# A decoder step's expert layer: V rows gathered per token and summed over partitions by TensorE, instead of gathered per slot and summed by TensorE and VectorE

## The chip, the cores and the metric

The kernel runs on one core of a Trainium2 chip. The metric is the device time of one execution in microseconds; lower is better. Engines are named as in the profile: PE is TensorE's matmul side, PEld its weight loads, DVE is VectorE, ACT ScalarE, POOL GpSimd and SP SyncE.

## The reference

A decoder layer for 1024 prompt tokens and 8 sample tokens, width 1024, all float32: a mixer (two recurrent branches and an output projection), then an expert layer, then a last RMSNorm. The change is in the last part, which the kernel does in its function `peer`:

```python
q = (xb @ wq).reshape(TOKEN_BLOCK, PEER_HEADS, 2, PEER_DQ // 2)     # 8 heads, two keys of 128
s = jnp.einsum('thcd,ckd->thck', q, subkeys)                        # 128 subkeys per side
sv, si = lax.top_k(s, PEER_TOPK)                                    # best 16 of each side
cand = (sv[:, :, 0, :, None] + sv[:, :, 1, None, :]).reshape(TOKEN_BLOCK, PEER_HEADS, -1)
...
top_v, top_pos = lax.top_k(cand, PEER_TOPK)                         # best 16 of the 256 sums
g = jax.nn.softmax(top_v.astype(jnp.float32), axis=-1).astype(xb.dtype)
u = u_tab[eidx]
a = jax.nn.gelu(jnp.einsum('td,thkd->thk', xb, u), approximate=False)
v = v_tab[eidx]
return jnp.einsum('thk,thkd->td', g * a, v)
```

So each token picks 8 x 16 = 128 experts (slots) out of 16384. For each it needs one row of U (1024 floats, 4 KB) for a dot product and one row of V (4 KB) for a weighted sum.

## The kernel before

The mixer runs first and leaves its result, not yet projected, in `mixT_d`. Then `peer` works on 8 tiles of 128 tokens (`CHUNKS`) and on the 8 sample tokens. Each engine has its own program; they meet through semaphores. All but the first tile, the last two and the ends run in loops (`Fori`).

Per tile: `out_proj` and `norm2` give the normed tokens h2; `transpose_h2`, `queries`, `transpose_q` and `score` (PE, with copies on ACT) give the scores of one head after another; `best_keys`, `best_sums` and `pick` (DVE) find the 16 experts of a head ("finding" below) and write them to `idx`, tokens on partitions. Finding works one tile ahead of the sums.

Gathers are indirect DMAs that POOL issues in its program order, one instruction per slot: 128 rows of 4 KB, one for each token of the tile, tokens on partitions. There are 8 x 128 for U and as many for V. `gather_u` goes to a ring of RU = 4 buffers, `gather_v` to one of RV = 8, and each waits until its buffer is free (line 1541 is the gather itself). In a step (one head: 16 slots) POOL first copies the head's indices with `stage` (line 1557), once for U of the next head and once for V of this one, and then alternates U of the next head and V of this head. So V runs one head, 16 slots, behind U.

U: DVE multiplies the gathered rows with h2 and sums (`dot_u`, line 1954), one instruction of 128x1024 per slot. After the 16 slots of a head ACT takes the gelu (line 1790) and DVE multiplies with the softmax weight (`weigh`).

V: the even slots are added by DVE (`add_v`, line 1970, 128x1024, into `vacc`). The odd slots go to PE: ACT scales the identity with the slot's weights (line 1799), and PE multiplies this 128x128 diagonal with the V rows, two halves of 512 columns, into the accumulators `acc` (line 1674). At the end of a tile PE adds `vacc` as well; ACT squares the sum (`squares`), DVE norms it (`final_norm`), and `start_acc` opens the next tile's accumulators with the residual. A float32 matmul of 512 columns stands in the trace as two records, so one slot on PE is four records of 128x512.

The sample's 8 tokens come after all tiles: SP spreads their h2, indices and weights over 128 partitions in 48 small DMAs (`spread_sample`), then 8 U and 8 V gathers follow, with stationaries of 8 columns on PE.

Of the kernel before, what the change touches and what calls it, by code (L numbers as in the profile page):

```python
# [6 lines left out]
U32 = mybir.dt.uint32  # L7
# [5 lines left out]
P = 128  # L13
# [1317 lines left out]
RV = 8  # L1331
RD = 8
PAIRS = PH // 2


def freed(count):


    return count + 10


def peer(nc, io, res):

    with ExitStack() as ctx:  # L1350
# [12 lines left out]
        g2 = sb("g2", [P, D])  # L1363
        fg = sb("fg", [P, D])
# [6 lines left out]
        hT = spare[:, (RV + 1) * D:(RV + 2) * D].rearrange("p (k t) -> p k t", k=KT)  # L1371
        qs = sb("qs", [P, 2 * DK])
        qT = sb("qT", [P, 2, P])
        ub = sb("ub", [P, RU, D])
        vacc = sb("vacc", [P, D])
        yt = sb("yt", [P, D])
        diag = sb("diag", [P, RD, P])
# [14 lines left out]
        idx_u = sb("idx_u", [P, 2, TOPK], U32)  # L1392
        idx_v = sb("idx_v", [P, 2, TOPK], U32)
        tvm = sb("tvm", [P, PH, TOPK])
        gsum = sb("gsum", [P, PH])
        g = sb("g", [P, 2, PH, TOPK])
        a = sb("a", [P, 2, TOPK])
        ga = sb("ga", [P, 2, TOPK])
        w = sb("w", [P, 2, TOPK])
# [13 lines left out]
        pqT = psum("pqT", [P, 512])  # L1413
# [23 lines left out]
        idx_done = sem("idx_done")  # L1437
        exp_done = sem("exp_done")
        g_done = sem("g_done")
        staged = sem("staged")  # L1440
# [3 lines left out]
        v_dve_used = sem("v_dve_used")  # L1444
        v_pe_used = sem("v_pe_used")
        gelu_done = sem("gelu_done")
        w_done = sem("w_done")
        diag_done = sem("diag_done")
        zeroed = sem("zeroed")
        residual_done = sem("residual_done")  # L1450
        acc_done = sem("acc_done")
# [11 lines left out]
        pool_mark = sem("pool_mark")  # L1463
        dve_mark = sem("dve_mark")
        sp_mark = sem("sp_mark")

        ident = res["ident"]
        block = ctx.enter_context(nc.Block())

        def tiles(eng, body):  # L1470

            with eng.Fori(0, CHUNKS // 2 - 1) as t:
                body(2 * t, 0, P, P)
                body(2 * t + 1, 1, P, P)
            body(CHUNKS - 2, 0, P, NS)
            body(CHUNKS - 1, 1, NS, None)

        @block.sync
        def _(sp):
            def load_tile(n, b, rows):  # L1480
                if rows == P:
                    sp.dma_start(x2[:, b, :], io["x_prompt"][bass.ds(n * P, P)]).then_inc(x_loaded, 16)
                    sp.dma_start(mT.rearrange("p k t -> p (k t)"),
                                 res["mixT_d"][bass.ds(n, 1)].rearrange("a p k t -> (a p) (k t)")).then_inc(mT_loaded, 16)
                else:
                    sp.dma_start(x2[0:NS, b, :], io["x_sample"]).then_inc(x_loaded, 16)

            load_tile(0, 0, P)
            for c in range(2):
                sp.dma_start(vb[:, c, 0:DK], io["peer_subkeys"][c]).then_inc(keys_loaded, 16)  # L1490
            sp.dma_start(g2[:], io["norm2_g"].partition_broadcast(P)).then_inc(params_loaded, 16)
            sp.dma_start(fg[:], io["final_g"].partition_broadcast(P)).then_inc(params_loaded, 16)
# [3 lines left out]

            sp.wait_ge(out_done, done(1))
            load_tile(1, 1, P)

            def spread_sample():  # L1500

                places = [slice(k * NS, (k + 1) * NS) for k in range(TOPK)]
                sp.wait_ge(h2_done, done(CHUNKS + 1))

                sp.wait_ge(out_done, done(CHUNKS))
                for to in places:
                    sp.dma_start(mT[to].rearrange("p k t -> p (k t)"), h2[0:NS, 0, :]).then_inc(rows_loaded, 16)
                sp.wait_ge(idx_done, done(CHUNKS * PH + PH))
                for k, to in enumerate(places):
                    sp.dma_start(idx_r[to, :], idx[0:NS, 0, :, k]).then_inc(places_loaded, 16)  # L1510
                sp.wait_ge(g_done, done(CHUNKS + 1))
                for k, to in enumerate(places):
                    sp.dma_start(g_r[to, :], g[0:NS, 0, :, k]).then_inc(rows_loaded, 16)

            def body(i, b, rows_next, rows_after):
                if rows_after is not None:

                    sp.wait_ge(residual_done, done(i + 1))
                    sp.sem_inc(sp_mark, 1)
                    sp.wait_ge(out_done, done(i + 2))  # L1520
                    sp.sem_inc(sp_mark, 1)
                    load_tile(i + 2, b, rows_after)
                else:
                    spread_sample()
                sp.wait_ge(y_done, done(i + 1))
                sp.sem_inc(sp_mark, 1)
                sp.dma_start(io["y_prompt"][bass.ds(i * P, P)], yt[:]).then_inc(y_stored, 16)

            tiles(sp, body)
            sp.wait_ge(y_done, done(CHUNKS + 1))  # L1530
            sp.dma_start(io["y_sample"], yt[0:NS, :]).then_inc(y_stored, 16)

            sp.wait_ge(y_stored, 16 * CHUNKS + 32)

        @block.gpsimd
        def _(pool):
            nc.gpsimd.iota(iota_i[:], [[1, TOPK]], base=0, channel_multiplier=0).then_inc(consts_done, 1)
            pool.sem_inc(staged, 2)
# [5 lines left out]
            def gather_u(dh, q, k):  # L1544

                pool.wait_ge(u_used, freed(dh * TOPK + k - RU + 1))
                pool.sem_inc(pool_mark, 1)
                gather(ub[:, k % RU, :], "peer_u", idx_u[:, q, k:k + 1], u_loaded[k % RU])
# [601 lines left out]
```

## Time and profile before

| | us |
|---|---|
| median of 3 runs | 5126.7 |
| the three runs | 5135.84, 5116.44, 5126.70 |
| span of the profiled execution (first to last instruction) | 5132.6 |
| mixer, in the span | 0 to about 1734 |
| `peer`: first tile's finding | about 1734 to 1895 |
| `peer`: alternating U and V gathers | 1895 to 5057 |
| `peer`: sample's tokens and end | 5057 to 5132.6 |

No time of the profiled execution is listed besides its span; the span lies inside the three runs, 5.9 us above their median. Busy shares over the whole span mix the mixer, in which POOL does next to nothing, with `peer`; they have to be read by stretch. Busy time of POOL is that of its instructions; the time between two of them, in which it dispatches the next, is not in it.

### The profile page before, as it was taken

To read this page: it belongs to the slowest core of one execution; us is meant where nothing else is said; L and a number is where in the kernel's file an instruction comes from. 1 tells how busy PE (TensorE), PEld (TensorE's weight loads), DVE (VectorE), ACT (ScalarE), POOL (GpSimd) and SP (SyncE) were. 2 spreads that over 40 slices of the span, in tenths; PEclk is the share of its full clock that TensorE was granted. 3 is DMA by queue.
4 is the path that set the end of the run, shared out by engine and by line. 5 is a ranking of instruction groups with operands and counts; after the bars stand their busy time and mean duration, and the time that the engine had idled before them with its cause. 6 is when DMAs were issued, how large, how long until landed. Compare 5 with 4: busy or idle time off the path is not lost.

```text
span 5132.6 us, 45374 instructions
## 1 busy us (share of the span) xinstructions
PE 3598.6 (70%) x9651; PEld 1762.3 (34%) x9651; DVE 3565.5 (69%) x8177; ACT 600.5 (12%) x1607; POOL 2475.1 (48%) x2248
## 2 busy tenths in 40 slices
PE   5799899899899646665666666665666656655665
PEld 3355355355355423232322323232232223222221
DVE  4357557556556487777787777778777777778775
ACT  2112122122122100010000000000001001000000
POOL 0000000000000047777777777777777777777774
PEclk7799999999899867777777777777777777777777
DMA  4210310310310359999999999999999999999996
GB/s 142 53 42 21 117 41 20 117 41 22 115 42 20 140 192 325 336 334 337 333 329 336 336 343 344 343 347 335 350 333 343 334 341 323 345 339 327 354 327 231
DMA packets 387545, 1212.76 MB, mean 236 GB/s; under 512 B 60792, under 2 KB 101296, under 8 KB 386392
## 3 DMA queue, kind: packets, MB, share of 16 engines
q0 software_dynamic: 308112, 1124.21, 60.6%
q1 hardware_dynamic: 79304, 87.29, 5.5%
q14 instruction: 103, 0.84, 0.0%
q8 instruction: 26, 0.43, 0.0%
HBM read 1181.66 MB, written 29.14 MB: 236 GB/s over the span
## 4 chain that ended last, share of the span: by engine, by line
issue 29%; POOL 14%; DMA 9%; DVE 7%; PE 5%; POOLq 1%; SPq 0%; DVEq 0%; ACT 0%; ACTq 0%
POOL c_ub L1541 7%; POOL weights L1541 6%; DMA weights<-in_peer_v,c_idx_v 6%; PE c_acc L1674 4%; DMA c_ub<-in_peer_u,c_idx_u 3%; DVE c_ub L1954 1%; POOL c_idx_v L1557 1%; DVE c_vacc L1970 1%; DVE c_si L1893 0%; PE c_psc L1665 0%; DVE c_rest L1894 0%; DVE c_si L1902 0%; PE c_pq L1645 0%; POOL c_idx_u L1557 0%; DVE c_sv L1899 0%
## 5 line engine op out<-in xcount | busy, mean ns | idle before, releaser
L1674 PE MATMUL c_acc<-weights,c_diag 128*128 128x512 f32 x2048 | 1487.9, 869 | 1162.5 <-DMA weights<-in_peer_v,c_idx_v 1134.9
L1954 DVE CUSTOM_DVE_ANT_0 c_ub<-c_ub,c_h 128x1024 f32<-128x1024 f32 x1024 | 1245.5, 1227 | 547.9 <-DMA c_ub<-in_peer_u,c_idx_u 512.0
L1541 POOL DMA_INDIRECT c_ub<-in_peer_u,c_idx_u x1024 | 1135.2, 1109 | 513.1 <-issue 276.1
L1541 POOL DMA_INDIRECT weights<-in_peer_v,c_idx_v x1024 | 1199.5, 1171 | 319.5 <-issue 311.2
L1674 PEld LDWEIGHTS c_acc<-weights,c_diag 128*128 128x128 f32 x2048 | 482.7, 258 | 1979.1 <-issue 1755.9
L821 PE MATMUL b_pj<-weights,b_hcB 128*128 128x512 f32 (+1 forms) x2560 | 1023.5, 557 | 1.1 <-ACT b_s_v L1049 1.1
L1970 DVE SCALAR_TENSOR_TENSOR c_vacc<-weights,c_w,c_vacc 128x1024 f32<-128x1024 f32 x512 | 656.2, 1282 | 20.0 <-DVE c_w L1962 15.1
L821 PEld LDWEIGHTS b_pj<-weights,b_hcB 128*128 128x128 f32 x2560 | 487.9, 192 | 487.7 <-issue 473.1
L482 POOL DMA_DIRECT2D weights<-in_w_in x40 | 36.0, 908 | 1118.3 <-PE b_pj L821 1096.2
L1645 PE MATMUL c_pq<-c_wq,weights 128*128 (+3 forms) x1152 | 281.7, 401 | 37.2 <-ACT weights L1768 36.5
L1645 PEld LDWEIGHTS c_pq<-c_wq,weights 128*128 128x128 f32 (+1 forms) x1152 | 218.5, 191 | 118.5 <-issue 52.5
L1790 ACT ACTIVATE c_ga<-c_a 128x16 f32<-128x16 f32 x64 | 13.8, 216 | 1797.6 <-DVE c_a L1954 1797.5
L1799 ACT ACTIVATE c_diag<-ident,c_w 128x128 f32<-128x128 f32 x512 | 169.0, 391 | 342.4 <-DVE c_w L1962 342.4
L887 PE MATMUL b_pj<-weights,hTs 128*8 128x512 f32 (+1 forms) x320 | 142.0, 609 | 50.1 <-DVE b_s_gateA L1233 38.6
L673 POOL DMA_DIRECT2D weights<-in_w_out x1 | 0.9, 879 | 360.1 <-PE b_pj L821 360.1
L1094 DVE TENSOR_SCALAR b_gtmp<-b_eA 128x256 f32<-128x256 f32 x32 | 9.4, 294 | 213.8 <-ACT b_eA L979 213.8
L1628 PE MATMUL c_po<-weights 128*128 (+2 forms) x448 | 127.5, 442 | 16.6 <-DMA weights<-mixT_d 16.6
L1628 PEld LDWEIGHTS c_po<-weights 128*128 128x128 f32 x448 | 96.4, 216 | 65.6 <-issue 53.9
L1153 DVE SCALAR_TENSOR_TENSOR b_y<-b_cbuf,b_taps,b_y 128x128 f32<-128x128 f32 x384 | 109.4, 347 | 12.6 <-ACT b_y L999 10.3
L1161 DVE RECIPROCAL b_ey<-b_ey 128x512 f32<-128x512 f32 x32 | 107.3, 3352 | 1.1
L1890 DVE MAX8 c_sv<-c_psc 128x8 f32<-128x128 f32 (+1 forms) x144 | 35.5, 287 | 86.0 <-PE c_psc L1665 85.4
L1169 DVE TENSOR_TENSOR b_attT<-b_trA,upper 32x32 f32<-32x32 f32 (+3 forms) x128 | 15.1, 171 | 104.5 <-PE b_pint L857 104.5
(335 smaller groups left out, 3383.0 us busy)
## 6 DMA issues: line engine op xcount, KB each, us to landing
weights<-in_w_in POOLq DMA_DIRECT2D x32, 1024.0 KB, 8.0
b_hcB<-hT_d SPq DMA_DIRECT2D x32, 512.0 KB, 3.6
c_ub<-in_peer_u,c_idx_u POOLq DMA_INDIRECT x1024, 6.0
weights<-in_peer_v,c_idx_v POOLq DMA_INDIRECT x1024, 6.1
b_s_C<-in_state_mlstm_c SPq DMA_DIRECT2D x8, 1024.0 KB, 12.5
out_s_c<-b_s_C SPq DMA_DIRECT2D x8, 1024.0 KB
c_wq<-in_peer_wq SPq DMA_DIRECT2D x4, 2048.0 KB, 19.1
a_x<-in_x_prompt SPq DMA_DIRECT2D x8, 512.0 KB, 4.7
```

Of the source, the lines that this page charges most:

```text
L821: last = nc.tensor.matmul(pj[g % 2][:, 0:WIDTH[g]], hc[:, b, k, :], w[g][:, k, :], start=(k == 0), stop=(k == KT - 1))
L887: last = nc.tensor.matmul(pj[g % 2][0:NS, 0:WIDTH[g]], res["hTs"][:, k, :], w[g][:, k, :], start=(k == 0), stop=(k == KT - 1))
L1153: last = nc.vector.scalar_tensor_tensor(out=y[:, t, :], in0=cbuf[:, b, t, j:j + P], scalar=taps[:, t // 2, t % 2, j:j + 1], in1=y[:, t, :] ...
L1161: chain(nc.vector.reciprocal(ey[:], ey[:]))
L1541: nc.gpsimd.indirect_dma_start(out=out, out_offset=None, in_=io[table], in_offset=bass.IndirectOffsetOnAxis(ap=at, axis=0)).then_inc(loade ...
L1557: nc.gpsimd.tensor_copy(to, idx[:, b, bass.ds(hd, 1), :].rearrange("p a k -> p (a k)"))\
L1628: last = nc.tensor.matmul(po[0:rows].rearrange("p a n -> p (a n)")[:, bass.ds(lo, width)], src, wout[:, k, bass.ds(lo, width)], start=(k = ...
L1645: last = nc.tensor.matmul(pq[0:rows, 0:2 * DK], hT[:, k, 0:rows], wq[:, k, bass.ds(hd * 2 * DK, 2 * DK)], start=(k == 0), stop=(k == KT - 1))
L1674: last = nc.tensor.matmul(acc[half][:], diag[:, (k // 2) % RD, :], vb[:, k % RV, half * 512:(half + 1) * 512], start=False, stop=False)
L1799: nc.scalar.activation(diag[:, (k // 2) % RD, :], ident[:], ACT.Copy, scale=w[:, q, k:k + 1])\
L1954: nc.vector.tensor_tensor_reduce(ub[:, k % RU, :], ub[:, k % RU, :], h2[:, b, :], 1.0, 0.0, ALU.mult, ALU.add, a[:, q, k:k + 1]).then_inc( ...
L1970: nc.vector.scalar_tensor_tensor(out=vacc[:], in0=vb[:, k % RV, :], scalar=w[:, q, k:k + 1], in1=vacc[:], op0=ALU.mult, op1=ALU.add).then_ ...
```

## The change

The loops of `peer` are unrolled: `peer_schedule()` writes out one list of items, and each engine goes through the list and does its part of each item. The V gathers change their layout: one gather per token instead of one per slot, with the token's 128 slots on the partitions. For that the indices of a tile are written a second time as floats (`idxf`), transposed by PE and copied by DVE to `idxT` (item `idxT`). The sum over slots is then one over partitions: the tile's weights w (tokens x slots) are transposed by PE (item `wT`) and ACT writes them to every 32nd column of a zeroed tensor Z (item `fill`), so that 32 columns cut out of Z at the right place have the token's weights in one column and zeros in 31. PE takes these 128x32 columns as the stationary, in one of four column positions, and adds the token's row to `acc` (item `v`), again two halves of 512 columns. DVE's adding, `vacc`, the diagonals on ACT and POOL's index copies are gone. The gathers stay 1024 of U and 1024 of V with 128 rows of 4 KB each, still alternating; since w of a tile is needed whole, V of a tile now alternates with U of the next tile: V is 128 slots behind U. The first tile's U stands alone, and so does the last tile's V. The V ring has 6 buffers instead of 8. The sample's U and V gathers are laid into the last tile's V.

```diff
 RU = 4
-RV = 8
-RD = 8
-PAIRS = PH // 2
+RV = 6
+V_LAG = 4
...
+def peer_schedule():
+
+    order = [("out", 0, 0), ("out", 0, 1), ("keysT", 0, 0), ("norm2", 0, 0), ("hT", 0, 0)]
+    for hd in range(PH):
+        order += [("q", 0, hd)]
+        if hd:
+            order += [("sc", 0, hd - 1), ("best", 0, hd - 1), ("sums", 0, hd - 1), ("pick", 0, hd - 1)]
+        order += [("qT", 0, hd)]
+        if hd:
+            order += [("u", 0, 3 * hd - 3), ("u", 0, 3 * hd - 2), ("u", 0, 3 * hd - 1)]
+    order += [("sc", 0, PH - 1), ("best", 0, PH - 1), ("sums", 0, PH - 1), ("pick", 0, PH - 1), ("softmax", 0, 0)]
+    early = 3 * (PH - 1)
+    order += [("u", 0, k) for k in range(early, early + V_LAG)]
+    for i in range(-1, CHUNKS):
+        n = i + 2
+        extra = {}
+        if n <= CHUNKS:
+            extra = {2: [("out", n, 0)], 4: [("out", n, 1)], 8: [("norm2", n, 0)], 10: [("hT", n, 0)],
+                     126: [("softmax", n, 0)]}
+            for hd in range(PH):
+                for step, item in enumerate(("q", "qT", "sc", "best", "sums", "pick")):
+                    extra.setdefault(14 + 14 * hd + 2 * step, []).append((item, n, hd))
+        if i + 1 < CHUNKS:
+            extra.setdefault(12, []).append(("idxT", i + 1, 0))
+        else:
+            for h in range(PH):
+                extra[40 + 4 * h] = [("us", CHUNKS, h)]
+                extra[84 + 4 * h] = [("vs", CHUNKS, h)]
...
+        for o in range(SLOTS):
+            order += extra.get(o, [])
+            if i >= 0:
+                order.append(("v", i, o))
+            k = o + V_LAG if i >= 0 else o + V_LAG + early
+            if i + 1 < CHUNKS and k < SLOTS:
+                order.append(("u", i + 1, k))
+        lead = [("u", i + 2, k) for k in range(V_LAG)] if i + 2 < CHUNKS else [None] * V_LAG
+        if i + 1 < CHUNKS:
+            order += [("gelu", i + 1, 0), lead[0], ("weigh", i + 1, 0), lead[1], ("wT", i + 1, 0)]
+        if i >= 0:
+            order += [("squares", i, 0)]
+        order += [lead[2]]
+        if i >= 0:
+            order += [("final", i, 0)]
+        if i + 1 < CHUNKS:
+            order += [("fill", i + 1, 0), ("start", i + 1, 0), lead[3]]
+    return [item for item in order if item is not None]
...
+        Z = sb("Z", [P, SLOTS * SUB + SUB])
...
+        def token(o):
+
+            return SUB * (o % NSUB) + o // NSUB
...
-            def stage(to, b, hd, count):
-                nc.gpsimd.tensor_copy(to, idx[:, b, bass.ds(hd, 1), :].rearrange("p a k -> p (a k)"))\
-                    .then_inc(staged, 1)
...
+                elif what == "v":
+                    turn, t = v_turn[n, k], token(k)
+                    if k == 0:
+                        pool.wait_ge(idxT_copied, n + 1)
+                        pool.wait_ge(sub_done, 1)
+                    after(pool, v_used, turn - RV + 1)
+                    gather(vb[:, turn % RV, :], "peer_v", idxT[:, n % 2, t:t + 1], v_loaded[turn % RV])
...
+                elif what == "v":
+                    turn, s, j = v_turn[n, k], k // NSUB, k % NSUB
+                    if k == 0:
+                        pe.wait_ge(fill_done, n + 1)
+                    pe.wait_ge(v_loaded[turn % RV], 16 * (turn // RV) + 16)
+                    lo = k * SUB + SUB - 1 - s
+                    for half in range(2):
+                        last = nc.tensor.matmul(acc[half][j * SUB:(j + 1) * SUB, :], Z[:, lo:lo + SUB],
+                                                vb[:, turn % RV, half * 512:(half + 1) * 512],
+                                                start=False, stop=(s == SUB - 1), tile_position=(0, j * SUB))
+                    last.then_inc(v_used, 1)
...
-            def add_v(dh, q, k):
-                dve.wait_ge(v_loaded[k % RV], 16 * (dh * (TOPK // RV) + k // RV) + 16)
-
-                dve.wait_ge(v_dve_used, freed(dh * (TOPK // 2) + k // 2))
-                nc.vector.scalar_tensor_tensor(out=vacc[:], in0=vb[:, k % RV, :], scalar=w[:, q, k:k + 1], in1=vacc[:],
-                                               op0=ALU.mult, op1=ALU.add).then_inc(v_dve_used, 1)
```

## Rows read from the trace of the kernel before

**Rows 1.** The page: 40 equal slices of the span, busy tenths

```profile
PE   5799899899899646665666666665666656655665
DVE  4357557556556487777787777778777777778775
POOL 0000000000000047777777777777777777777774
DMA  4210310310310359999999999999999999999996
```

**Rows 2.** Windows: us, PE, PEld, DVE, ACT, POOL busy (count), PEclk, DMA share, GB/s

```profile
1895.00:5031.00 3136.00, 1928.43 (x4120) 875.59 (x4118) 2394.76 (x4931) 244.58 (x751) 2361.32 (x2122) 0.76 0.93 337
...
1800.00:1809.00 9.00, 8.53 (x34) 5.67 (x33) 7.24 (x28) 0.66 (x2) 3.53 (x4) 1.00 1.02 412
```

**Rows 3.** Groups by line, POOL, 1895 to 5057: busy us, mean ns | idle before, releasers

```profile
L1541 POOL DMA_INDIRECT weights<-in_peer_v,c_idx_v x1015 | 1191.0, 1173 | 316.8 <-issue 308.5 <-PE c_acc L1674 3.4 <-DVE c_a L1954 2.9
L1541 POOL DMA_INDIRECT c_ub<-in_peer_u,c_idx_u x1000 | 1106.6, 1107 | 446.4 <-issue 270.2 <-DVE c_a L1954 107.9 <-POOL c_idx_v L1557 59.0
L1557 POOL COPY c_idx_v<-c_idx 128x16 uint32 x48 | 43.6, 908 | 10.4 <-POOL c_idx_u L1557 10.4
```

**Rows 4.** Timeline, POOL and DVE, from 3200: start, us, instruction

```profile
3200.46 1.23 DVE L1954 CUSTOM_DVE_ANT_0 c_ub<-c_ub,c_h 128x1024 f32<-128x1024 f32 x1 [0.68 <-DMA c_ub<-in_peer_u,c_idx_u]
3200.91 1.60 POOL L1541 DMA_INDIRECT c_ub<-in_peer_u,c_idx_u  x1 [0.30 <-issue]
3202.81 0.95 POOL L1541 DMA_INDIRECT weights<-in_peer_v,c_idx_v  x1 [0.30 <-issue]
```

**Rows 5.** Timeline, two adds on DVE beside a V gather, from 5043

```profile
5043.36 2.72 DVE L1970 SCALAR_TENSOR_TENSOR c_vacc<-weights,c_w,c_vacc 128x1024 f32<-128x1024 f32 x2
5045.78 1.13 POOL L1541 DMA_INDIRECT weights<-in_peer_v,c_idx_v  x1 [0.30 <-issue]
```

**Rows 6.** Line 1541, all gathers from 2000 to 5050

```profile
DMA to landing us min/median/max: 4.1/6.0/8.3
```

**Rows 7.** PE: four records are one V slot; last, a window with its clock

```profile
2410.28 3.75 PE L1674 MATMUL c_acc<-weights,c_diag 128*128 128x512 f32 x4 [5.00 <-DMA weights<-in_peer_v,c_idx_v]
5058.34 1.95 PE L1674 MATMUL c_acc<-weights,c_diag 128*128 128x512 f32 x4 [1.28 <-DMA weights<-in_peer_v,c_idx_v]
...
5054.00:5066.00 12.00, 8.92 (x22) 2.99 (x20) 9.19 (x30) 0.00 (x0) 3.21 (x4) 1.00 0.68 258
```

**Rows 8.** PE with 8-column stationaries, and the clock in a window of it

```profile
546.21 13.90 PE L887 MATMUL b_pj<-weights,hTs 128*8 128x512 f32 x32
...
550.00:554.00 4.00, 4.00 (x11) 0.87 (x10) 3.61 (x14) 0.75 (x2) 0.00 (x0) 1.00 1.03 387
```

**Rows 9.** Timeline, first tile: two heads' finding begins, two dots, a gather after its buffer

```profile
1777.88 0.50 DVE L1890 MAX8 c_sv<-c_psc 128x8 f32<-128x128 f32 x2 [16.55 <-PE c_psc L1665]
...
1787.95 0.50 DVE L1890 MAX8 c_sv<-c_psc 128x8 f32<-128x128 f32 x2
...
1829.69 1.22 DVE L1954 CUSTOM_DVE_ANT_0 c_ub<-c_ub,c_h 128x1024 f32<-128x1024 f32 x1
1830.58 1.15 POOL L1541 DMA_INDIRECT c_ub<-in_peer_u,c_idx_u  x1 [26.13 <-DVE c_a L1954]
1830.83 1.22 DVE L1954 CUSTOM_DVE_ANT_0 c_ub<-c_ub,c_h 128x1024 f32<-128x1024 f32 x1
```

**Rows 10.** PE's projection and queries; norm and opening of a tile; last V sums

```profile
1738.98 15.66 PE c_po L1628 x32
2441.16 3.62 PE L1645 MATMUL c_pq<-c_wq,weights 128*128 x16
5075.40 0.16 DVE L1977 TENSOR_TENSOR c_fstat<-c_fin 128x1 f32<-128x1 f32 x1 [4.27 <-ACT c_yt L1813]
5079.68 3.58 PE L1683 MATMUL c_acc<-c_x,ident 8*8 8x512 f32 x4 [5.61 <-DVE c_yt L1982]
5117.92 7.03 PE L1751 MATMUL c_acc<-weights,c_w_sel 128*8 128x512 f32 x16 [1.91 <-DVE c_w_sel L2051]
```

More of the change, by code:

```diff
@@ L1461, in peer @@
         sample_order = sem("sample_order")
[L1463 to L1465 removed]
         ident = res["ident"]
[L1468 to L1476 removed]
+        order = peer_schedule()
@@ L1495, in _ @@
                     .then_inc(wq_loaded, 16)
[L1497 to L1522, printed above, removed]
+            load_tile(1)
+            for i in range(CHUNKS):
+                if i + 2 <= CHUNKS:
+                    load_tile(i + 2)
                 else:
                     spread_sample()
[L1525 to L1533, printed above, removed]
+                    store_y(CHUNKS)
+                store_y(i)
+            sp.wait_ge(y_stored, 16 * (CHUNKS + 1))
         @block.gpsimd
@@ L1745, in _ @@
-            start_acc(CHUNKS, 0, NS)
-            for h in range(PH):
-                if h % (PH // 2) == 0:
-                    pe.wait_ge(w_done, done(CHUNKS * PH + 1 + h // (PH // 2)))
-                pe.wait_ge(v_loaded[h], 16 * (CHUNKS * SLOTS // RV) + 16)
-                for half in range(2):
-                    last = nc.tensor.matmul(acc[half][0:NS, :], w_sel[:, h, :], vb[:, h, half * 512:(half + 1) * 512],
-                                            start=False, stop=(h == PH - 1))
@@ L1802, in softmax_exp @@
-            def softmax_exp(n, rows):
-                act.wait_ge(idx_done, done(n * PH + PH))
-                nc.scalar.activation(tvm[0:rows], tvm[0:rows], ACT.Exp).then_inc(exp_done, 1)
-            def squares(i, rows):
-                act.wait_ge(acc_done, done(i + 1))
-                act.wait_ge(y_stored, 16 * i + 16)
-                for half in range(2):
-                    last = nc.scalar.activation(yt[0:rows, half * 512:(half + 1) * 512], acc[half][0:rows, :],
-                                                ACT.Square, accum_out=fin[0:rows, half:half + 1])
-                last.then_inc(squares_done, 1)
@@ L1829, in _ @@
-            copy_hT(0, P)
-            with act.Fori(0, PAIRS) as p:
-                for q in range(2):
-                    copy_q(0, 2 * p + q, P)
-                    copy_qT(0, 2 * p + q, P)
-            softmax_exp(0, P)
-            copy_hT(1, P)
-            step(0, 0, 1, 0, P)
-            tiles(act, body)
-            for half in range(2):
-                heads = slice(half * PH // 2, (half + 1) * PH // 2)
-                act.wait_ge(u_used, freed(CHUNKS * SLOTS + (half + 1) * PH // 2))
-                nc.scalar.activation(a_r[:, heads], a_r[:, heads], ACT.Gelu).then_inc(gelu_done, 1)
```

642 lines of the change are left out of this document (280 added, 362 removed).

## The prediction

> **What bounds the kernel now.** I read the page's slices first [rows 1]. The change touches only the part from slice 15 on, and there two rows stand near their limit: POOL's busy tenths are 7 and DMA's are 9, while PE has 6 and DVE 7. So either the DMA engines or POOL, which issues the gathers, sets the pace. The window from 1895 to 5031 puts numbers to it: DMA share 0.93 at 337 GB/s [rows 2]. That looks like a full DMA, so I looked for a stretch in which more went through: in 1800 to 1809, with several gathers queued, the same engines moved 412 GB/s at a share of 1.02 [rows 2]. The DMA can take more than it gets, though not much more.
>
> POOL's groups decide it [rows 3]. Its time from 1895 to 5057 is 3162 us: 1191 + 1107 us in gathers, idle time before gathers of 763 us, and 101 us left for the index copies and the gaps between them (0.91 us for one of V; those of U are shorter). Of that idle time 579 us are "issue", 0.30 us ahead of each gather, which is POOL's own; 59 us is the wait for its own index copy; only 108 + 3 + 3 us are waits for a buffer that DVE or PE still holds. POOL's own program is the critical chain; buffers come free in time almost always, and PE, DVE and the V landing wait for POOL. One U and one V gather (a pair) take 3162 / 1007 = 3.14 us.
>
> What is in those 3.14 us? A gather takes 0.95 us if nothing interferes [rows 4], plus 0.30 us of issue: 2 x 1.245 = 2.49. The means are 1.173 and 1.107 us [rows 3], together 0.39 us more than twice 0.945. The timeline shows what lengthens them: the gather that starts at 3200.91, inside the dot product 3200.46 to 3201.69, takes 1.60 us and ends 0.82 us after the dot, while the gather of 3202.81, started with DVE free, takes 0.95 [rows 4]. A gather that starts in a dot waits for the dot's end. The rest, 3.14 - 2.49 - 0.39 = 0.26 us, is index copies with their waits (101 + 59 us, 0.15 per pair) and waits for buffers (0.11).
>
> **The change part by part.** *POOL's index copies* go: -0.15 us per pair. The waits they are replaced by (indices transposed, once per tile, 12 slots into the tile before) are long satisfied.
>
> *DVE's adding goes* (0.64 us per pair). DVE is not the bound, so its own time is worth nothing. What it does to POOL I bound from both sides: nothing at all, or a share of the 0.39 us in proportion to its time beside the dots, 0.64 / (1.23 + 0.64), 0.13 us. Beside two adds back to back a gather that starts 0.3 us before the end of the second takes 1.13 us, 0.19 longer [rows 5]; the adds are half as many as the dots and mostly follow a dot at once, so the gather that waited for the dot is already through when the add has begun. Nearer to nothing: I take 0.03. So 0.36 us of waiting for dots stays.
> The Trainium skill (SBUF, State Buffer, section on SBUF's two separate sides) says that POOL cannot write DMA descriptors while DVE holds the port pair that they share, and counts an operation with two SBUF inputs as a holder where POOL reads SBUF as well. Dots and adds both have two inputs, so by the page the 0.13 us would be the value and the total some 90 us lower; the rows agree for the dot; what they show for the add is smaller.
>
> *V on PE.* One V gather is four records of 512 columns as before, but all 1024 gathers go to PE instead of 512. Four records take 1.95 us at the full clock, 3.75 us at the half [rows 7]. A narrow stationary is not shown with these shapes; with 8 columns, 32 records ran in 13.9 us, 0.43 each, at granted clock 1.00 [rows 8]. So neither a longer matmul nor a clock that stays low is to be expected from 32 columns. Now PE's mean clock is 0.76 [rows 2], since it waits 4 to 5 us between V slots and the next one finds the half clock [rows 7]; where V slots follow with gaps about 1 us the clock stays 1.00 [rows 7]. After the change a V comes every 3 us and the gap is about 1 us, which is this second case. PE's work per tile at the full clock: 128 x 1.9 = 243, queries 8 x 3.6 = 29, projection 15.7, transposes, scores and opening about 16: some 304 us in a tile of 380. It keeps up.
>
> *Start of a tile.* PE needs w transposed and filled, and the accumulators normed away, before V 0. Count from the issue of V 127: landing 6.0 [rows 6], its sum 2, transposition and squares about 2, norm 4.3 [rows 10], opening 2: V 0 starts at 16.4. Then V 0, V 1, half a projection (7.8 [rows 10]), V 2, V 3, the other half, V 4: ended at 41.8. POOL meanwhile issues four U, then V 0 at 7.4 and V 10 at 37; V 10 needs the buffer of V 4 (6 buffers) and starts up to 0.8 us after it is free (a gather waiting for a dot's buffer starts at 1830.58, and the dots' ends beside it are 1829.7 and 1830.8 [rows 9]), at 42.6. That is 5.5 us lost; with norm2's wait for the projection on DVE, behind which dots queue, I take 8 us per tile, 0.06 per pair. The other buffer waits stay as they are, 0.06.
>
> A pair after: 2.49 + 0.36 + 0.06 + 0.06 = 2.97 us.
>
> *U of the first tile alone.* Up to 1895 little changes: 25 dots (28.6 us) instead of 16 and a norm, and 6 us of waiting for the first landing, against POOL's two copies less; I keep 1895. Then 103 U gathers have no V beside them. Bound from below, DVE's work: 103 x 1.14 (dots back to back [rows 9]) + 8 x 10.07 (finding, from one head's start to the next [rows 9]) + 6.5 for norm2 = 205 us. From above, the ring of 4: landing 5.3 (between the shortest, 4.1, and the median [rows 6]), dot 1.2, 0.8 to reissue, 7.3 / 4 = 1.82 us each, plus finding without overlap: 275. Finding in three pieces covers part of the ring's round trip; I take the middle, 240, and 3 us for the turn: 2138. These 243 us move 103 gathers where the kernel now moves 155: this is the price of the lag, about 80 us.
>
> *Seven tiles of pairs:* 7 x 128 x 2.97 = 2661, less 7 for the five gathers ahead: 4792.
>
> *V of the last tile alone:* V 0 starts 16 us later, then PE paces (1.9 us against 1.25 on POOL, no dots): 243; the sample's sums, now inside, 17; norm and store after the last sum, 9 (the last sums end at 5124.95, the span at 5132.6 [rows 10]). End: 4792 + 16 + 243 + 17 + 9 = 5077. The sample's own 75 us after the last tile (the span less 5057) are mostly gone; they are in this sum already. Unrolling, fill (one ACT pass per tile) and the transposes cost nothing here: ACT is busy 245 of 3136 us [rows 2].
>
> 5077 against the span of 5132.6 is -56 us, -1.1%; taken off the median of 5126.7: 5071, say 5070.
>
> **Rivals.** *The queue is full after all* (the other sign). For: the share of 0.93 over 3136 us, and a median landing of 6.0 us against a shortest of 4.1 [rows 6]. Against: 412 GB/s at 1800. If DMA already holds the pair at 3.13, the gains on POOL turn into waits and only the lag's price remains: 5077 + 896 x 0.16 = 5220, slower. It decides from 3.03 us per pair on (56 / 896 above my 2.97). Sign of it: landing times near 8 us and POOL waiting for dots.
>
> *POOL runs freer.* With DVE lighter, buffers are never late and fewer gathers start in a dot: 2.80 per pair, and the last V's are paced by POOL, 1.3 us. 5077 - 152 - 75 = 4850.
> By the Trainium skill (TensorEngine Tiling, performance considerations and key properties) matmuls in different column positions may run at the same time; consecutive V's are in different ones, so the last tile's V would cost less than 1.9 us on PE, as in this case; no row here shows two positions in flight.
>
> *PE paces.* Gaps of 1.1 us may not hold the clock for thousands of microseconds: the window that shows it is 12 us long [rows 7]. At today's 0.76 PE's tile is 304 / 0.76 = 400 us against 380: 5077 + 7 x 20 = 5217 if it holds throughout, about 5140 if half the time.
>
> *Something in the new form costs:* instructions of the unrolled programs fetched late, or rows picked by one token (16 of a head share few keys) that meet in the memory. No row prices it; 5% on the gathers is 130 us: 5200.
>
> **How the numbers follow.** Forecast 0.47 (own range 5010 to 5130), full queue 0.20, freer POOL 0.15, PE 0.12, form 0.06. Pair time between 2.80 and 3.13 is -152 to +143 us, the first tile +-35: the range 4940 to 5200 leaves out the fastest of the second rival and the slowest ends of the others. Half a per cent (26 us) is about what a measurement tells from no change. Faster than 5101: four fifths and more of the forecast's 0.47, all of 0.15, a little of PE's: 0.60. Within: 0.16. Slower than 5152: 0.24.
>
> **What would show it.** In the profile after: pair spacing on POOL of 2.97 us from about 2140 to 4800; gathers still 0.95 or up to 2.0 us, long ones only where a dot runs; no copies on POOL; DMA share above 0.95; PE busy about 0.8 with a clock over 0.9; between 1895 and 2140 a stretch with DMA at half; between 4810 and 5060 V alone with PE near full. Landing above 7.5 us with POOL waiting for buffers would make me wrong through the queue; a clock of 0.75 with PE full through PE; a first tile longer than 275 us through the lag.

## The result, and the profile after

The changed kernel takes 4920.3 us (median of 4 runs, 4907.7 to 4929.1) against 5131.3 us (4 runs, 5116.4 to 5148.2) of the kernel before on the same chip: ratio 0.9593, 95% interval 0.9565 to 0.9621. It is 4.1% faster where 1.1% was forecast, and outside the range of 4940 to 5200. The profiled execution has a span of 4915.5 us.

The page's slices of the changed kernel, in the order of [rows 1] with PEclk added:

```profile
PE   5699899899999853157777777767777777777789
DVE  4466656646656658866666666656666656666620
POOL 0000000000000014567767767767767767777765
PEclk7799999999989976589999999999989999999999
DMA  4210410410410146789999999999999999999999
```

The 6 and 7 of DMA are mostly the first tile's U alone. Behind the 8 the pairs run with DMA at 9, and PE's granted clock has risen from the 0.76 of [rows 2] to 0.97.

Three windows of it, with the columns of [rows 2]: the first tile's U, the pairs of seven tiles, the last tile's V.

```profile
1895.00:2104.00 209.00, 52.25 (x209) 42.14 (x209) 171.04 (x429) 7.22 (x18) 121.70 (x97) 0.63 0.73 240
2104.00:4687.00 2583.00, 1942.80 (x5290) 581.09 (x5290) 1626.23 (x4042) 81.99 (x187) 1933.34 (x1789) 0.97 0.97 367
4687.00:4915.00 228.00, 201.10 (x570) 50.39 (x569) 23.19 (x68) 4.77 (x16) 139.89 (x144) 0.97 0.93 344
```

In the pairs the DMA share is 0.97 at 367 GB/s against 0.93 at 337. A granted clock of 0.97 is nearly all the time at 2.4 GHz, the upper of its two levels; PE is busy 1943 of 2583 us there.

POOL's groups by line in the pairs, which answer to [rows 3]:

```profile
L1588 POOL DMA_INDIRECT weights<-in_peer_v,c_idxT x896 | 1028.0, 1147 | 346.4 <-issue 199.8 <-PE c_acc L1710 146.6
L1588 POOL DMA_INDIRECT c_ub<-in_peer_u,c_idx x893 | 905.8, 1014 | 303.3 <-issue 268.6 <-DVE c_a L1902 34.7
```

A pair takes 2583 / 896 = 2.88 us: 2 x 0.945, and 0.27 by which gathers are longer (1.147 + 1.014 - 1.89; before 0.39), and 0.73 of idle time (346.4 + 303.3 over 896), that is 0.60 of issue and 0.13 of waits for buffers. The copies are gone. So where [rows 3] gave 3.14 the parts that moved are the copies with their waits, 0.15, and the lengthening of gathers, 0.12; waits for buffers stayed about where they were.

How gathers and dots now lie, in the timeline of POOL and DVE of the changed kernel:

```profile
3438.85 0.93 POOL L1588 DMA_INDIRECT c_ub<-in_peer_u,c_idx  x1 [0.30 <-issue]
3439.03 1.22 DVE L1902 CUSTOM_DVE_ANT_0 c_ub<-c_ub,c_h 128x1024 f32<-128x1024 f32 x1 [1.28 <-DMA c_ub<-in_peer_u,c_idx]
3440.09 0.98 POOL L1588 DMA_INDIRECT weights<-in_peer_v,c_idxT  x1 [0.30 <-issue]
...
3441.37 0.94 POOL L1588 DMA_INDIRECT c_ub<-in_peer_u,c_idx  x1 [0.30 <-issue]
3441.55 1.23 DVE L1902 CUSTOM_DVE_ANT_0 c_ub<-c_ub,c_h 128x1024 f32<-128x1024 f32 x1 [1.29 <-DMA c_ub<-in_peer_u,c_idx]
3442.61 0.97 POOL L1588 DMA_INDIRECT weights<-in_peer_v,c_idxT  x1 [0.30 <-issue]
```

The dot starts 0.2 us after a U gather has started, and that gather keeps its 0.93 us. The V gather comes when the dot is nearly over and loses 0.03. DVE waits for the next landing, whose time follows POOL's. Dots and gathers walk in step, at the cheap place. At 3200 in the kernel before [rows 4] the gather of 3200.91 came 0.45 into a dot and took 1.60. Such stretches exist after the change too (3437.01, 1.54 us), only fewer.

To count them, I call a gather held by a dot or an add if it takes over 0.99 us and ends 0.76 to 0.90 us after that instruction's end. From 2300 to 4600 in the kernel before, dots held 430 of 1465 gathers by 0.62 us each and adds 60 by 0.35; in the changed kernel dots held 554 of 1601 by 0.38. Per pair, waiting for dots fell from 0.365 to 0.265 us and waiting for adds from 0.03 to nothing. The place in the dot is what differs: of the gathers that start inside a dot, 255 of 705 did so in its first 0.4 us before, 109 of 783 after.

### The profile page after: what moved, and what is told of

Same layout as the page of the kernel before. It is cut to its first block, busy times and chain, and to the rows that moved or that the text cites. A ratio compares the mean times of both kernels' runs of the same rounds, so it can differ in the third digit from the quotient of the medians.

```text
span 4915.5 us, 38276 instructions
## 1 busy us (share of the span) xinstructions
PE 3810.6 (78%) x11459; PEld 1541.3 (31%) x11459; DVE 2952.9 (60%) x7681; ACT 437.3 (9%) x1045; POOL 2278.9 (46%) x2121
## 4 chain that ended last, share of the span: by engine, by line
POOL 23%; DMA 17%; PE 12%; issue 8%; DVE 6%; ACT 0%; SPq 0%; DVEq 0%; ACTq 0%; POOLq 0%
DMA weights<-in_peer_v,c_idxT 13%; POOL weights L1588 12%; POOL c_ub L1588 11%; PE c_acc L1710 7%; DMA c_ub<-in_peer_u,c_idx 3%; PE c_po L1636 2%; DVE c_ub L1902 2%; PE c_pq L1659 1%; DMA weights<-mixT_d 1%; PE c_acc L1700 1%; DVE c_hot L1855 0%; DVE c_hot L1851 0%; DVE c_es L1857 0%; DVE c_yt L1879 0%; PE c_po L1719 0%
## 5 line engine op out<-in xcount | busy, mean ns | idle before, releaser
L1710 PE MATMUL c_acc<-weights,c_Z 128*32 128x512 f32 x4096 | 1721.0, 602 | 532.8 <-DMA weights<-in_peer_v,c_idxT 530.5
L1588 POOL DMA_INDIRECT weights<-in_peer_v,c_idxT x1024 | 1148.8, 1122 | 413.1 <-issue 213.6
L1588 POOL DMA_INDIRECT c_ub<-in_peer_u,c_idx x1024 | 1068.6, 1044 | 509.1 <-issue 295.7
L1710 PEld LDWEIGHTS c_acc<-weights,c_Z 128*32 128x32 f32 x4096 | 346.4, 109 | 1777.8 <-DMA weights<-in_peer_v,c_idxT 1136.7
L1659 PE MATMUL c_pq<-c_wq,weights 128*128 128x256 f32 (+1 forms) x1152 | 276.8, 395 | 2.3 <-ACT weights L1735 2.3
L1675 PE MATMUL c_psc<-c_subT,c_qT 128*128 128x128 f32 (+1 forms) x288 | 55.3, 320 | 151.6 <-DVE c_rest L1819 150.7
L1636 PE MATMUL c_po<-weights 128*128 128x512 f32 x256 | 128.6, 662 | 55.4 <-DMA weights<-mixT_d 55.4
L1675 PEld LDWEIGHTS c_psc<-c_subT,c_qT 128*128 128x128 f32 (+1 forms) x288 | 40.4, 199 | 196.1 <-issue 192.7
L1636 PEld LDWEIGHTS c_po<-weights 128*128 128x128 f32 x256 | 53.4, 214 | 130.8 <-issue 87.3
L1902 DVE DVE_READ_ACCUMULATOR2_ANT c_a<- 128x1 f32 x1024 | 83.5, 82 | 0.0
```

The source lines that it names most:

```text
L1588: nc.gpsimd.indirect_dma_start(out=out, out_offset=None, in_=io[table], in_offset=bass.IndirectOffsetOnAxis(ap=at, axis=0)).then_inc(loade ...
L1636: last = nc.tensor.matmul(po[0:rows, k, :], src, wout[:, kt, k * 512:(k + 1) * 512], start=(kt == 0), stop=(kt == KT - 1))
L1659: last = nc.tensor.matmul(pq[0:rows, 0:2 * DK], hT[:, kt, 0:rows], wq[:, kt, k * 2 * DK:(k + 1) * 2 * DK], start=(kt == 0), stop=(kt == KT ...
L1675: last = nc.tensor.matmul(psc[k % 2][0:rows, c * NK:(c + 1) * NK], qT[:, c, 0:rows], subT[:, c, :], start=True, stop=True)
L1710: last = nc.tensor.matmul(acc[half][j * SUB:(j + 1) * SUB, :], Z[:, lo:lo + SUB], vb[:, turn % RV, half * 512:(half + 1) * 512], start=Fal ...
L1902: nc.vector.tensor_tensor_reduce(ub[:, turn % RU, :], ub[:, turn % RU, :], h2[:, b, :], 1.0, 0.0, ALU.mult, ALU.add, a[:, b, k:k + 1]).the ...
```

## Experiments

"Pair" below is the time from the first V gather of tile 1 to that of tile 7, over 768. It is 3.139 us in the kernel before (2279.64 to 4690.03), 2.872 in the changed one (2481.26 to 4687.01). A time with one figure is that of one run; spans of the profiled executions lie 1.5 to 2 us under it.

| run | built on | us | pair, us | of it held by dots | by adds |
|---|---|---|---|---|---|
| (kernel before) | | 5131.3 (4 runs) | 3.139 | 0.365 | 0.03 |
| (changed kernel) | | 4920.3 (4 runs) | 2.872 | 0.265 | 0 |
| e1_short_dot | after | 4697.8 | 2.699 | 0.01 | 0 |
| e2_same_column | after | 4950.8 | 2.877 | 0.245 | 0 |
| e3_pool_copies | after | 4992.2 | 2.933 | 0.274 | 0 |
| e4_slot_rows | after | 4930.6 | 2.880 | 0.258 | 0 |
| e6_dve_adds | after | 5163.6 | 3.092 | 0.310 | 0.157 |
| e7_proj_later | after | 4904.7 (4 runs) | 2.844 | 0.273 | 0 |
| e5_before_all_pe | before | 5149.4 | 3.154 | 0.288 | 0 |
| e8_before_short_dot | before | 4845.6 | 2.865 | 0 | 0.180 |
| e9_before_short_add | before | 5066.1 | 3.082 | 0.356 | 0 |
| e12_copies_twice | before | 5195.8 | 3.205 | 0.328 | 0.03 |
| e10_h2_in_psum | after | 4762.4 (4 runs) | 2.702 | 0 | 0 |
| e11_psum_proj | e10 | 4727.9 (4 runs) | 2.663 | 0.01 | 0 |
| e13_psum_off | e10 | 4919.1 | 2.868 | 0.261 | 0 |

The last two columns are the count described above, from 2300 to 4600, summed and divided by half the number of gathers.

**Is it the dots that lengthen gathers, and has the DMA room?** Theory A: POOL's own program paces both kernels, and less of DVE in its way is the gain. Rival B: one token's rows come cheaper from memory. Rival C: the DMA engines are the bound after the change.

```diff
-nc.vector.tensor_tensor_reduce(ub[:, turn % RU, :], ub[:, turn % RU, :], h2[:, b, :], 1.0, 0.0,
+nc.vector.tensor_tensor_reduce(ub[:, turn % RU, 0:32], ub[:, turn % RU, 0:32], h2[:, b, 0:32], 1.0, 0.0,
```

> The changed kernel with U's dot products over 32 of 1024 columns; it leaves out the rest of the dot. In the changed kernel a pair of gathers (one U, one V) takes 2.88 us. If POOL's own program paces it, the 0.27 us per pair by which gathers are longer than 0.945 us goes (no gather can wait for a dot of 0.1 us), and the pair falls to 2.6 us, some 250 us off the whole: 4660 to 4700. If the DMA engines pace it at their share of 0.97, the landings grow instead, POOL waits for the buffers, and the pair stays within 0.05 of 2.85: above 4850.

Measured 4697.8. POOL's group of V in it, 2300 to 4600, and a window of the same stretch:

```profile
L1588 POOL DMA_INDIRECT weights<-in_peer_v,c_idxT x883 | 833.0, 943 | 388.0 <-issue 231.1 <-PE c_acc L1710 156.3 <-DVE c_a L1902 0.6
...
2300.00:4600.00 2300.00, 1841.29 (x5063) 541.40 (x5062) 644.05 (x3641) 75.81 (x177) 1594.14 (x1691) 0.97 0.99 391
```

The mean gather is 0.943 us and the engines move 391 GB/s: C is out at 2.87 us per pair. But the pair fell by 0.17 and not by 0.27; the other 0.10 came back as waits for buffers, and a U landing now takes 9.4 us in the median against 6.1. At a share of 0.99 the DMA engines are the next bound, close behind.

**The rows of one token.**

```diff
-nc.tensor.transpose(pT[:, 3 * P:4 * P], idxf[:, b, :], ident[:]).then_inc(idxT_done, 1)
+nc.tensor.matmul(pT[:, 3 * P:4 * P], ident[:], idxf[:, b, :], start=True, stop=True).then_inc(idxT_done, 1)
```

> The changed kernel with the table of indices copied to idxT untransposed, so that one V gather fetches the rows of one slot for 128 tokens, as before the change, and not those of one token's 128 slots. It sums other experts' rows than the reference. If rows picked by one token lie better in the memory and this is where the gain came from, the pair goes back towards 3.1 us and the whole above 5000. If POOL's program paces, no change: within 15 us of 4915.

Measured 4930.6, pair 2.880 against 2.872: one token's rows are worth 0.008 us per pair at most. B is out.

**POOL's copies, put back and doubled.**

```diff
+hh = n * PH + k // TOPK
+pool.wait_ge(idx_done, hh + 1)
+for c in range(2):
+    nc.gpsimd.tensor_copy(staged_idx[:, c, :], idx[:, b, k // TOPK, :]).then_inc(staged, 1)
+    pool.wait_ge(staged, 2 * hh + c + 1)
```

> The changed kernel with two index copies on POOL, each with a wait for its end, put back for every 16 gathers of U (nobody reads the copies). If POOL's program is the chain, each costs what it cost before, 0.15 us per pair: the pair goes from 2.88 to 3.03 and the whole to 5040 to 5060. If the DMA engines or TensorE pace it, the copies vanish in waits: within 20 us of 4915.

Measured 4992.2, pair +0.061, under half of what the copies' rows in the kernel before add up to. But the copies are shorter here, 0.30 us each in the mean, and their own rows add up to 0.055 us per pair: they cost what their rows show. In the kernel before:

```diff
 def stage(to, b, hd, count):
+    nc.gpsimd.tensor_copy(to, idx[:, b, bass.ds(hd, 1), :].rearrange("p a k -> p (a k)")).then_inc(staged_first, 1)
+    pool.wait_ge(staged_first, done(count))
+    pool.sem_inc(pool_mark, 1)
```

> The kernel before with each of its two index copies per 16 pairs made twice, each with its wait; the same computation. The trace of the kernel before puts 0.15 to 0.16 us per pair on them, but two copies put back into the changed kernel cost only 0.07. If a copy in the looped program of POOL costs what its rows show, the pair goes from 3.14 to 3.28 and the whole to 5240 to 5260. If its cost there is 0.07 as in the unrolled one, and the rest of the 0.15 comes from something that the rows put down to it, 5180 to 5200.

Measured 5195.8, pair +0.066. POOL's groups of it, 2300 to 4600:

```profile
L1543 POOL DMA_INDIRECT weights<-in_peer_v,c_idx_v x717 | 834.8, 1164 | 222.2 <-issue 213.2 <-PE c_acc L1680 7.3 <-DVE c_a L1960 1.7
L1543 POOL DMA_INDIRECT c_ub<-in_peer_u,c_idx_u x717 | 782.0, 1091 | 323.5 <-issue 196.4 <-DVE c_a L1960 82.3 <-POOL c_idx_v L1563 43.5
```

By their rows the second copies add 0.09 us per pair (the wait behind the last copy is not doubled). Gathers are 1.164 + 1.091 us here and 1.175 + 1.110 in the same stretch of the kernel before, 0.03 less. I take this to be dots that DVE works off while POOL copies; no run tests it. So extra copies cost 0.06 to 0.07 us per pair in either program, for 0.055 and 0.09 in rows. Neither run takes away the two copies of the kernel before: what their 0.15 in rows was worth net is bounded by these, not measured.

**The adds, put back and taken away.**

```diff
+if k % 2:
+    after(dve, add_order, add_count[0])
+    after(dve, y_done, finals[0])
+    nc.vector.scalar_tensor_tensor(out=fg, in0=fg, scalar=1.0, in1=fg, op0=ALU.mult,
+                                   op1=ALU.max).then_inc(add_order, 1)
+    add_count[0] += 1
```

> The changed kernel with a scalar_tensor_tensor of DVE over 128x1024 in fp32 put back behind every second dot product, as the adds of V stood before, on a constant that it leaves as it is. If the shorter waits of POOL (0.27 us per pair after, 0.39 before) come from the adds having gone, they come back: the pair goes to 3.00, the whole to 5010 to 5040. If the adds themselves cost POOL only what was seen in them before (21.6 us over 302 adds), the pair goes to 2.91 and the whole to 4930 to 4950.

Measured 5163.6, pair 3.092, slower than the kernel before: more than either theory gave. U's group in it, 2300 to 4600:

```profile
L1589 POOL DMA_INDIRECT c_ub<-in_peer_u,c_idx x746 | 899.2, 1205 | 252.8 <-issue 214.7 <-DVE c_a L1905 37.3 <-PE c_acc L1711 0.9
```

What an add does here, in the timeline of POOL and DVE:

```profile
3212.72 1.22 DVE L1910 SCALAR_TENSOR_TENSOR weights<-weights 128x1024 f32<-128x1024 f32 x1
3212.76 1.99 POOL L1589 DMA_INDIRECT c_ub<-in_peer_u,c_idx  x1 [0.30 <-issue]
```

Two dots ran just before this add without a gap. The gather starts as the add does and is held to the add's end. Adds hold 117 of 1492 gathers by 1.00 us each, 0.157 us per pair, and dots hold 0.310 instead of 0.265. So two thirds of the 0.22 that the pair grew by is the adds' own hold, and the rest is in good part the dots, which stand at worse places. In the kernel before:

```diff
-nc.vector.scalar_tensor_tensor(out=vacc[:], in0=vb[:, k % RV, :], scalar=w[:, q, k:k + 1], in1=vacc[:],
+nc.vector.scalar_tensor_tensor(out=vacc[:, 0:32], in0=vb[:, k % RV, 0:32], scalar=w[:, q, k:k + 1],
+                               in1=vacc[:, 0:32],
```

> The kernel before with DVE's adds of V over 32 of 1024 columns; it leaves out the rest of those slots. Adds put back into the changed kernel cost 0.22 us per pair (2.88 to 3.10), ten times what I counted from gathers that started in one. If that is what they cost in the kernel before too, its pair goes from 3.14 to 2.92 and the whole to 4920 to 4960 (less what dots that now run more regularly give). If the adds in the kernel before stood in places that cost POOL nearly nothing, as the prediction had it, 0.03 per pair: 5090 to 5130.

Measured 5066.1, pair -0.057: between the two, and nearer to the prediction's 0.03 than to 0.22. Dots hold 0.356 us per pair as before (0.365), so the adds' going alone does not free the gathers from dots.

> The kernel before with U's dot products over 32 of 1024 columns; it leaves out the rest of the dot. If gathers are lengthened by dots alone, the 0.39 us per pair goes: 3.14 to 2.77, some 370 us off: 4750 to 4780. If the adds hold gathers as well, a lengthening of 0.1 us per pair stays in place, and the whole is about 4850. If the DMA engines held the kernel before at its pace: above 5050.

Its edit is that of the first diff, at line 1954. Measured 4845.6, pair 2.865, close to the second forecast: gathers are 1.079 and 0.994 us in 2300 to 4600, so 0.18 us per pair of waiting stays. The timeline, POOL and DVE, shows on what:

```profile
3206.15 1.28 DVE L1970 SCALAR_TENSOR_TENSOR c_vacc<-weights,c_w,c_vacc 128x1024 f32<-128x1024 f32 x1
3206.56 1.71 POOL L1541 DMA_INDIRECT weights<-in_peer_v,c_idx_v  x1 [0.30 <-DVE c_a L1954]
```

An add holds a gather as a dot does, to its end and 0.84 us beyond. With dots gone, adds hold 323 gathers by 0.45 us each. With dots there the same adds held only 60: of the 294 gathers that start in an add, 217 do so 1.0 us or more into it, as here in the kernel before:

```profile
3204.06 1.24 POOL L1541 DMA_INDIRECT c_ub<-in_peer_u,c_idx_u  x1 [0.30 <-issue]
3204.41 1.28 DVE L1970 SCALAR_TENSOR_TENSOR c_vacc<-weights,c_w,c_vacc 128x1024 f32<-128x1024 f32 x1
3205.61 0.95 POOL L1541 DMA_INDIRECT weights<-in_peer_v,c_idx_v  x1 [0.30 <-issue]
```

The first gather was held by the dot that ended at 3204.49 and ends 0.81 us after it; the next starts 0.30 us later, 1.20 us into an add of 1.28, and loses nothing.

> The kernel before with all slots of V summed by TensorE through diagonals, and none added by DVE; the same computation. If the adds made the dots irregular and so the gathers longer, then taking them away alone gives most of the drop from 0.39 to 0.27 us per pair: 5010 to 5040. If the adds cost POOL nothing, only the few buffer waits change: 5100 to 5130, unless diagonals on ScalarE (128 per tile and TensorE's 3.0 us pace) become the bound.

```diff
-                for k in range(1, TOPK, 2):
+                for k in range(TOPK):
...
-nc.scalar.activation(diag[:, (k // 2) % RD, :], ident[:], ACT.Copy, scale=w[:, q, k:k + 1])
+nc.scalar.activation(diag[:, k % RD, :], ident[:], ACT.Copy, scale=w[:, q, k:k + 1])
```

Measured 5149.4. Gathers are shorter (1.101 and 1.091 us; dots hold 0.288 us per pair), but POOL now waits 111 us for PE and 106 us for DVE before U gathers in 2300 us: new waits took what the adds' going gave. It is outside both forecasts and prices neither.

**Column positions.**

```diff
-            return SUB * (o % NSUB) + o // NSUB
+            return o
...
-turn, s, j = v_turn[n, k], k // NSUB, k % NSUB
+turn, s, j = v_turn[n, k], k % SUB, k // SUB
```

> The changed kernel with 32 consecutive V gathers in the same column position of TensorE instead of consecutive ones in the four positions; the same sum. If positions overlap (that is why backlogged V's followed each other at 1.25 us), they now follow at 1.7 to 1.9 us: the last tile takes 35 to 60 us longer and each tile's start a few us more, together 4950 to 5010. If the 1.25 us came from something else (records lost, or a shorter matmul with 32 columns), it stays at 1.25 and the time within 10 us of 4915.

Measured 4950.8. From the last tile's first V gather to the end are 251 us against 228, 22 of the 34 us by which the span is longer; the other 12 lie ahead of the first V gather (2116.4 against 2104.7), where the edit has no part, so the total reached the forecast's edge partly by luck, and the 35 to 60 us forecast for the last tile were too many. PE in the last tile, first the changed kernel, then this one:

```profile
4745.37 10.67 PE L1710 MATMUL c_acc<-weights,c_Z 128*32 128x512 f32 x32 [0.73 <-DMA weights<-in_peer_v,c_idxT]
```

```profile
4743.54 31.95 PE L1710 MATMUL c_acc<-weights,c_Z 128*32 128x512 f32 x78
```

At four records per V that is 1.33 us per V in changing positions, 1.64 in one (over all 128 V of the tile PE is busy 1.40 and 1.71 us per V). So sums in changing positions overlap more than those in one. The run does not tell whether the positions work side by side, or whether only sums into the same rows of `acc` hold each other up.

**The projection.**

```diff
-extra = {2: [("out", n, 0)], 4: [("out", n, 1)], 8: [("norm2", n, 0)], 10: [("hT", n, 0)],
+extra = {7: [("out", n, 0)], 11: [("out", n, 1)], 14: [("norm2", n, 0)], 16: [("hT", n, 0)],
...
-extra.setdefault(14 + 14 * hd + 2 * step, []).append((item, n, hd))
+extra.setdefault(18 + 13 * hd + 2 * step, []).append((item, n, hd))
```

> The changed kernel with the projection of the next tile put after V 7 and V 11 of a tile instead of V 2 and V 4, and norm2, transposition and heads moved with it; the same computation. At present the projection holds the ring of six V buffers (9.6 us, after 7.6 us of waiting for its load) just after a tile's turn, and POOL waits some 11 to 14 us per tile. If that is the cause, seven tiles give back about 8 us each, 50 to 80 us: 4840 to 4870. If the stall is only the turn itself (transposition, norm), less than 15 us.

Measured 4904.7 (ratio to the kernel before 0.9567, 0.9544 to 0.9591). What it aimed at is this, POOL and PE of the changed kernel at a tile's start:

```profile
3611.94 9.61 PE L1636 MATMUL c_po<-weights 128*128 128x512 f32 x16 [7.63 <-DMA weights<-mixT_d]
...
3623.66 0.93 POOL L1588 DMA_INDIRECT weights<-in_peer_v,c_idxT  x1 [9.14 <-PE c_acc L1710]
```

The 9.1 us are gone in e7, but two waits of about 3 us stand where its projection's halves now are, and smaller ones beside them: 0.028 us per pair less in the trace, 3.6 us per tile, and not the 8 expected. In the total the two kernels cannot be told apart: the interval of the ratio overlaps with that of the changed kernel (0.9565 to 0.9621).

**The dot's operand, and the version that beats both.** The normed rows are copied to PSUM once per tile, and the dots read them there:

```diff
+elif what == "hp":
+    act.wait_ge(h2_done, n + 1)
+    if n:
+        act.wait_ge(u_used, u_turn[n - 1, SLOTS - 1] + 1)
+    nc.scalar.activation(hp[:], h2[:, b, :], ACT.Copy).then_inc(hp_copied, 1)
...
-nc.vector.tensor_tensor_reduce(ub[:, turn % RU, :], ub[:, turn % RU, :], h2[:, b, :], 1.0, 0.0,
+nc.vector.tensor_tensor_reduce(ub[:, turn % RU, :], ub[:, turn % RU, :], hp[:], 1.0, 0.0,
```

> The changed kernel with DVE's dots reading the normed rows of the tile from PSUM instead of SBUF (copied there once per tile by ScalarE; scores and queries share a bank to make room); the same computation. If gathers wait for a dot because it reads two operands from SBUF (the Trainium skill, SBUF, State Buffer, section on its two separate sides, says that POOL is kept out only then), the 0.27 us per pair goes as with the short dots, less 1 to 2 us per tile for the copy: pair 2.70, whole 4710 to 4760. If any long DVE instruction delays a gather, nothing is won: 4915 to 4940, more if a dot takes longer from PSUM.

> As the one with the normed rows in PSUM, with the projection of the next tile after V 7 and V 11 and the load that it waits for issued in the tile before. If both stalls are real and add up, 3 to 8 us per tile less than that one: 4680 to 4730. If POOL now runs into the DMA engines (388 GB/s was moved with short dots), the two are within 15 us of each other.

> The kernel with the normed rows in PSUM, with only the operand of the dots set back to the rows in SBUF; copy to PSUM, shared bank and order of the turn as there; the same computation. If the source of the dot's second operand is what freed POOL, gathers are 1.08 us again and the whole 4910 to 4940. If the gain came from the other edits of that kernel, it stays near 4762.

Measured 4762.4 (ratio 0.9279, 0.9235 to 0.9323), 4727.9 (0.9217, 0.9174 to 0.9260) and 4919.1. POOL and DVE in the timeline of e10; then V's group, 2300 to 4600, of e10 and of e13; then that window of e11:

```profile
3205.96 1.22 DVE L1918 CUSTOM_DVE_ANT_0 c_ub<-c_ub,c_hp 128x1024 f32<-128x1024 f32 x1 [1.32 <-DMA c_ub<-in_peer_u,c_idx]
3206.34 0.94 POOL L1593 DMA_INDIRECT weights<-in_peer_v,c_idxT  x1 [0.30 <-issue]
```

```profile
L1593 POOL DMA_INDIRECT weights<-in_peer_v,c_idxT x867 | 817.4, 943 | 367.3 <-issue 228.4 <-PE c_acc L1719 133.1 <-DVE c_a L1918 5.8
```

```profile
L1593 POOL DMA_INDIRECT weights<-in_peer_v,c_idxT x800 | 914.3, 1143 | 314.8 <-issue 183.3 <-PE c_acc L1719 131.5
```

```profile
2300.00:4600.00 2300.00, 1851.13 (x5121) 545.45 (x5119) 1486.85 (x3711) 82.78 (x186) 1623.52 (x1714) 0.97 1.01 395
```

The dot takes its 1.22 us as ever; a gather that starts 0.38 us into it takes 0.94. Set back one operand, and all 157 us are lost again. The Trainium skill (SBUF — State Buffer, section on SBUF's two separate sides) names this condition, a DVE operation with two SBUF inputs against a GpSimd one that reads SBUF (and DVE's 2-port modes, which no run here tests); the runs agree, for the dot by e10 against e13 and for the add by e8. e11 adds the projection's later place and an earlier load of `mixT_d`: 34 us more. Its DMA share is 1.01 at 395 GB/s, so what is left to win on POOL's side is little.

## Why the prediction was wrong

Direction and bound were right: POOL's own program paced the kernel, DMA had room, PE kept up at a granted clock of 0.97. Against the sum of 5077 the span is 4915.5, 162 us less, and it splits by the prediction's terms:

- **Pairs: 2661 forecast, 2582 measured (-79).** 0.60 of issue, 2 x 0.945 and 0.12 of buffer waits (0.13 measured) held. The copies' 0.15 went as forecast in the rows. The term that failed is "so 0.36 us of waiting for dots stays": it is 0.27 (0.265 by the count), 81 us of the 162. I treated the waiting as a property of the dots, of which there are as many as before; it depends on where in a dot a gather starts, and that on everything else POOL and DVE do between. 64 adds of this size per tile held POOL 0.03 us per pair in the kernel before and 0.157 in e6. What moved the starts is open. The adds' going does not do it by itself (e9: dots still hold 0.356); with all V on PE in the kernel before, dots hold 0.288, but new waits came with it (e5); doubled copies take them to 0.328 (e12). The regular step of the rows at 3438 was seen, not tested; a run that shifts only the phase was not made.
- **The add's own price.** I read [rows 5] as "nearer to nothing" when that gather had started 0.3 us before the add's end. It was a row of the same law as the dot's: held to the end, here a short rest. As a price of the adds in the kernel before, 0.03 was still the better value (0.03 by the count, 0.06 by e9); that 0.13 would have given the pair nearly right, 90 us of the sum, would have been luck, since the gain came from the dots. The Trainium skill (SBUF — State Buffer, section on SBUF's two separate sides) counts an operation with two SBUF inputs as a holder, the add like the dot, which e8 shows for the add (0.180 us per pair); it gives no price.
- **Start of the pairs: 2131 forecast (2138 less the five gathers ahead), 2104.7 measured (-26).** The 103 U gathers took 230 us (1866.2 to 2095.9) for 240, well inside the bounds (205 and 275). The 1895 for their start was 29 us late: the first U gather is at 1783.1, seven heads at 11.9 us each follow, and U 24 starts at 1866.2; what made these heads quicker was not tested. From the last of them to V 0 POOL took 8.8 us, with the next tile's four U gathers in it, where the sum had 3 less 7: 13 us more. The lag's price is real: 97 gathers in 209 us, 2.15 each, where a pair's half is 1.44: some 70 us for 80 forecast.
- **Last tile and end: 285 forecast, 228 measured (-57).** The lag of V 0 (4687.0 to 4702.6, 15.6 us for 16) and the end (8.6 for 9) held. In "then PE paces (1.9 us)" the price failed: in a queue PE takes 1.33 us per V (1.40 over the tile), and V and sample sums together take 204 us for 260. PE still paces much of it: it is busy 196 of the 204 us, and from 4811 to 4891 the chain that ended last runs mostly through its sums. The rival of the freer POOL had 1.3 us, with a chance of 0.15, though paced by POOL. e2 shows that the change of position is part of it: 1.64 us in one position. The Trainium skill (TensorEngine Tiling, key properties) says that tiles work independently and in parallel, and the trace agrees, as far as 1.33 goes.
- **Tile start.** 8 us per tile forecast; of the six starts from 2481 on, POOL loses 12 to 15 us waiting for V buffers in five (9.1 and 4.2, with 0.3 of issue in each, in the tile of 3611) and 3 in the sixth. The projection waits 7.6 us for its load, which the prediction did not have. Waits elsewhere are shorter, since 0.13 per pair covers it all.
- **The rivals.** Full queue: no, e1 moves 391 GB/s. PE: clock 0.97 through the whole stretch. New form: by e4 one token's rows are worth 0.008 us per pair at most; nothing was seen of instruction fetches. Freer POOL came closest (4850), with its time per V in the last tile and with about half of its pair of 2.80; but buffers were as late as before, and as many gathers start in a dot, at better places.

Open: what sets the step between dots and gathers, what brought the pairs' start forward, and so whether another order of the same work would lose it again.

## What to carry to other kernels

Where one engine waits for another's instruction to end, the price is not a sum of rows but depends on the phase: as many adds of the same size held POOL five times as long in one program as in another (0.157 and 0.03 us per pair), so bound such a term by zero and by the full waiting rather than by a share. Ask first whether DVE instructions with both inputs in SBUF run beside indirect DMAs issued by POOL; if so, moving one operand to PSUM may free POOL (157 us of 4919 here, for one copy per tile). And a stationary of 32 columns should be costed by the rate at which several positions run together, if consecutive matmuls use different ones (1.33 us here, 1.90 alone).

## What the runs showed of the hardware that I had not expected

- A dot of 128x1024 fp32 with one operand in PSUM takes the same 1.22 us as with both in SBUF, and a gather that starts in it takes 0.94 us instead of up to 2 (e10).
- One core that gathered scattered rows of 4 KB moved 391 to 395 GB/s for 2300 us (e1, e11), with the landing's median at 9.4 and 7.3 us; before, only a window of 9 us had shown 412 [rows 2].
- Four V's in four column positions take 1.33 us each where one alone takes 1.90: against one position, queued (1.64, e2), four give a factor of 1.2, not four.
